# Gates of the rest projection: multiplied by GpSimd from a copy in SBUF instead of by VectorE from the bank

## The edit

ScalarE writes the Tanh as before and then copies the same bank to a new tile `raw`, one slot for each of the two gates; this copy frees the bank. GpSimd makes the gate from SBUF alone in two instructions, the Tanh times `raw`, then plus `raw`. VectorE has no gates any more. GpSimd clears the solve's tiles between the gates instead of ahead of everything: two at the start, the others behind the gates of the tile in which the group's store begins.

```diff
@@ -705,6 +705,7 @@
         qk = [ph.sb(f"qk{i}", [P, 1024]) for i in range(2)]
         junk = ph.sb("junk", [P, 1024])
         gains = ph.sb("gains", [P, 5])
+        raw = ph.sb("raw", [P, 2, 512])
         ident = ph.sb("ident", [P, P])
         qs = ph.sb("qs", [P, 3, 16])
         al = [ph.sb(f"al{i}", [P, B, B]) for i in range(2)]
@@ -713,7 +714,7 @@
         tm = ph.banks("tm", 4)
         tr = ph.banks("tr", 2)
         s = {n: ph.sem(n) for n in (
-            "w2", "w3", "w4", "const", "gains_ready", "u_in0", "u_in1", "tm_ready", "tm_act", "tm_dve", "qk_sq", "qk_sum", "qk_mean", "qk_root",
+            "w2", "w3", "w4", "const", "gains_ready", "u_in0", "u_in1", "tm_ready", "tm_act", "gated", "gate_step", "qk_sq", "qk_sum", "qk_mean", "qk_root",
             "qkn", "tr_ready", "tr_evac", "tok_stored0", "tok_stored1", "qk_stored0", "qk_stored1", "al_in0", "al_in1", "cleared", "step", "solved",
             "turned", "stored")}
         block = ph.ctx.enter_context(nc.Block())
@@ -752,7 +753,7 @@
             def store_tok(t):
                 sp.wait_ge(s["tm_act"], 5 * t + 3)
                 sp.dma_start(v_v[t], tok_out[t % 2][:, 0, :]).then_inc(s[f"tok_stored{t % 2}"], 16)
-                sp.wait_ge(s["tm_dve"], 2 * t + 2)
+                sp.wait_ge(s["gated"], 2 * t + 2)
                 for i in range(2):
                     sp.dma_start(g_v[i][t], tok_out[t % 2][:, 1 + i, :]).then_inc(s[f"tok_stored{t % 2}"], 16)
 
@@ -798,12 +799,26 @@
 
         @block.gpsimd
         def _(pool):
-            for j in range(NJ):
+            def clear(j):
                 if j >= 2:
                     pool.wait_ge(s["stored"], 256 * (j - 1))
                 nc.gpsimd.memset(tt[j % 2][:, :, :], 0.0).then_inc(s["cleared"], 1)
                 pool.wait_ge(s["cleared"], 2 * j + 1)
                 nc.gpsimd.memset(tt[j % 2][:, :, :].rearrange("p s t -> p (s t)")[:, ::B + 1], 1.0).then_inc(s["cleared"], 1)
+
+            def gate(t, u):
+                pool.wait_ge(s["tm_act"], 5 * t + u + 1)
+                out = tok_out[t % 2][:, u - 2, :]
+                nc.gpsimd.tensor_tensor(out, out, raw[:, u - 3, :], ALU.mult).then_inc(s["gate_step"], 1)
+                pool.wait_ge(s["gate_step"], 2 * t + u - 2)
+                nc.gpsimd.tensor_tensor(out, out, raw[:, u - 3, :], ALU.add).then_inc(s["gated"], 1)
+            clear(0)
+            clear(1)
+            for t in range(NT):
+                for u in (3, 4):
+                    gate(t, u)
+                if t - 1 in finished and finished[t - 1] + 2 < NJ:
+                    clear(finished[t - 1] + 2)
 
         @block.scalar
         def _(act):
@@ -847,7 +862,10 @@
                             act.wait_ge(s[f"tok_stored{t % 2}"], 48 * (t // 2))
                         nc.scalar.copy(tok_out[t % 2][:, 0, :], tm[n % 4][:, :]).then_inc(s["tm_act"], 1)
                     else:
-                        nc.scalar.activation(tok_out[t % 2][:, u - 2, :], tm[n % 4][:, :], ACT.Tanh, scale=0.5).then_inc(s["tm_act"], 1)
+                        nc.scalar.activation(tok_out[t % 2][:, u - 2, :], tm[n % 4][:, :], ACT.Tanh, scale=0.5)
+                        if t:
+                            act.wait_ge(s["gated"], 2 * t + u - 4)
+                        nc.scalar.copy(raw[:, u - 3, :], tm[n % 4][:, :]).then_inc(s["tm_act"], 1)
                 root(t)
 
         @block.vector
@@ -893,25 +911,16 @@
                 st.settle()
                 nc.vector.tensor_tensor(qk_v3, qk_v3, qs[:, 2, :].unsqueeze(2).to_broadcast([P, 16, DA_DIM]), ALU.mult).then_inc(s["qkn"], 1)
 
-            def gate(t, u):
-                n = 5 * t + u
-                dve.wait_ge(s["tm_act"], n + 1)
-                nc.vector.scalar_tensor_tensor(tok_out[t % 2][:, u - 2, :], tok_out[t % 2][:, u - 2, :], 1.0, tm[n % 4][:, :],
-                                               ALU.add, ALU.mult).then_inc(s["tm_dve"], 1)
-
             dve.wait_ge(s["const"], 96)
             for h in range(DA_HEADS):
                 nc.vector.tensor_scalar(gains[:, h:h + 1], gains[:, h:h + 1], DA_DIM ** -0.5 / SLOPES[h], None, ALU.mult).then_inc(s["gains_ready"], 1)
             for t in range(NT):
                 if t:
-                    gate(t - 1, 4)
                     qk_norm(t - 1)
                 solve(3 * t)
                 solve(3 * t + 1)
                 qk_sums(t)
                 solve(3 * t + 2)
-                gate(t, 3)
-            gate(NT - 1, 4)
             qk_norm(NT - 1)
 
         @block.tensor
@@ -936,10 +945,7 @@
                     if t == 0 and u >= 2:
                         pe.wait_ge(s[f"w{u}"], 16)
                     if n >= 4:
-                        if (n - 4) % 5 < 3:
-                            pe.wait_ge(s["tm_act"], n - 3)
-                        else:
-                            pe.wait_ge(s["tm_dve"], 2 * ((n - 4) // 5) + (n - 4) % 5 - 2)
+                        pe.wait_ge(s["tm_act"], n - 3)
                     for k in range(KC):
                         last = nc.tensor.matmul(tm[n % 4][:, :], uT[b % 2][:, k, half], w[:, k, at:at + 512], start=(k == 0), stop=(k == KC - 1))
                     last.then_inc(s["tm_ready"], 1)
```

## The program it belongs to

```python
def hybrid_layer(h, p_i, lam_init, prm):
    u = rmsnorm(h, prm['norm_pre'])
    proj = u @ prm['w_in']
    c = centred_conv(proj[..., :o0], prm['rw_conv_w'], prm['rw_conv_b'])
    y_rw = rwkv7_mixer(c, ...)
    y_rw = y_rw * jax.nn.silu(proj[..., o0:o1])             # gate 0
    y_da = diff_attention_mixer(proj[..., o1:o2], proj[..., o2:o3], proj[..., o3:o4], ...)
    y_da = y_da * jax.nn.silu(proj[..., o4:])               # gate 1
    h = h + jnp.concatenate([y_rw, y_da], axis=-1) @ prm['w_out']
    ...
```

## Baseline

| | |
|---|---|
| median of 3 runs | 3749.05 us (3742.22 to 3749.46) |
| the profiled execution | 3744.75 us, span 3743.0 us |
| TensorE busy, matmuls | 3479.2 us, 93% of the span |
| VectorE busy | 2335.3 us, 62% |
| ScalarE busy | 1409.3 us, 38% |
| GpSimd busy | 382.0 us, 10% |
| mean granted TensorE clock | 0.975 of full |

### Profiler output for the unedited kernel

One profiled execution on the slowest core, in us unless ns is written; L12 is line 12 of the kernel. 1 busy time (PEld: TensorE's weight loads), 2 busy tenths in 40 slices (PEclk: granted clock), 3 DMA queues, 4 the chain that ended last, 5 costly groups with the idle time before them and its releaser, 6 DMA issues. The chain is left out here.

```text
span 3743.0 us, 56377 instructions
## 1 busy us (share of the span) xinstructions
PE 3479.2 (93%) x21081; PEld 2281.9 (61%) x21081; DVE 2335.3 (62%) x4283; ACT 1409.3 (38%) x2572; POOL 382.0 (10%) x679
## 2 busy tenths in 40 slices
PE   7999998799999997999999986899999959999998
PEld 5788886344444446777777773566777634444444
DVE  3555555799999944566665655777777734444443
ACT  3445444132332322222222204566666622323322
POOL 0343333000000002222222200000000000000000
PEclk9999999899999998999999998999999979999999
DMA  4353435522222224433333352300000041222121
GB/s 145 134 163 116 138 120 174 184 73 102 100 101 92 84 87 131 132 116 106 107 107 107 107 164 79 96 11 14 11 14 11 12 185 54 80 80 80 59 74 44
DMA packets 307944, 355.04 MB, mean 95 GB/s; under 512 B 122380, under 2 KB 234712, under 8 KB 305312
## 3 DMA queue, kind: packets, MB, share of 16 engines
q1 hardware_dynamic: 294304, 341.82, 27.8%
q10 hardware_dynamic: 13440, 10.49, 0.9%
HBM read 194.95 MB, written 157.29 MB: 94 GB/s over the span
## 5 line engine op out<-in xcount | busy, mean ns | idle before, releaser
L595 PE MATMUL cv_pj<-cv_uT,w 128*128 128x257 f32 (+1 forms) x2240 | 503.3, 382 | 0.0
L595 PEld LDWEIGHTS cv_pj<-cv_uT,w 128*128 128x128 f32 (+1 forms) x2240 | 410.4, 186 | 89.1 <-issue 21.8
L1592 PE MATMUL at_g<-at_kT,at_qz 64*128 64x512 f32 x1088 | 303.6, 634 | 30.8 <-DMA at_kT<-scratch_q_kT 25.5
L875 DVE TENSOR_TENSOR rs_tt<-rs_tt,rs_tmp 128x63 f32<-128x63 f32 (+31 forms) x315 | 288.9, 917 | 10.8
L873 DVE TENSOR_TENSOR rs_tmp<-rs_tt,rs_al 128x63 f32<-128x63 f32 (+31 forms) x315 | 284.2, 902 | 15.6 <-DMA rs_al<-scratch_ablk 6.0
L1615 PEld LDWEIGHTS at_pb<-at_v,at_attT 128*128 128x128 f32 x2176 | 249.8, 192 | 64.6 <-issue 47.0
L1544 DVE CUSTOM_DVE_ANT_0 at_sca<-at_g,at_nd 128x1024 f32<-128x1024 f32 (+1 forms) x144 | 167.8, 1166 | 183.5 <-PE at_g L1592 183.0
L1863 PE MATMUL fn_gb<-fn_wg,fn_hT 128*128 128x512 f32 x640 | 278.0, 592 | 1.7 <-ACT fn_hT L1722 1.7
L1863 PE MATMUL fn_hb<-fn_wo,fn_mixT 128*128 128x512 f32 x640 | 279.4, 594 | 0.3 <-ACT fn_mixT L1722 0.3
L1615 PE MATMUL at_pb<-at_v,at_attT 128*128 128x128 f32 x2176 | 265.1, 279 | 13.0 <-ACT at_attT L1502 13.0
L944 PE MATMUL rs_tm<-w,x_pair 128*128 128x512 f32 x480 | 214.1, 604 | 32.4 <-DMA rs_gains<-in_da_k_norm_dram 19.8
(11 more groups left out here) (256 smaller groups left out, 5773.7 us busy)
## 6 DMA issues: line engine op xcount, KB each, us to landing
un_pk<-scratch_packs SPq DMA_DIRECT2D x80, 640.0 KB, 3.9
scratch_packs<-cv_pk SPq DMA_DIRECT2D x19, 2048.0 KB, 6.7
w<-in_w_in_dram SPq DMA_DIRECT2D x6, 2048.0 KB, 12.0
x_pair<-in_x_dram SPq DMA_DIRECT2D x20, 512.0 KB, 3.6
scratch_uT<-cv_uT SPq DMA_DIRECT2D x5, 2048.0 KB, 7.9
scratch_ablk<-cv_ab SPq DMA_DIRECT2D x80, 128.0 KB, 3.6
rs_al<-scratch_ablk SPq DMA_DIRECT2D x5, 2048.0 KB, 8.9
scratch_gate<-rs_tok_out SPq DMA_DIRECT2D x40, 256.0 KB, 2.4
```

What stands on the lines that cost most here:

```text
L595: last = nc.tensor.matmul(pj[n % 3][0:r, 0:HALF], w[:, c, m * P:m * P + r], uT[b % 2][:, c, HALF * hf:HALF * hf + HALF], start=(c == 0), s ...
L875: last = nc.vector.tensor_tensor(target, target, part, ALU.add)
L1592: last = nc.tensor.matmul(gb[m][:, c * 512:(c + 1) * 512], qz[par][rows, h, :], kT[rows, h, at:at + 512], start=True, stop=True)
```

## Measured

Change in run time: +1.0%.

The changed kernel takes 3783.16 us (median; 3780.83 to 3784.66) beside 3745.64 us for the kernel before in the same comparison: ratio 1.010, 95% interval 1.0082 to 1.0117. It is slower by 37.5 us. The forecast was 3732 us, faster, in a range of 3724 to 3750 us.

A forecast was written before the change was run, and what follows sets the result against it. TensorE was taken to bound the rest projection: 16.8 us of waits and perhaps some 2 us of clock dips go, 1 to 2 us come at the stage's end, net about 17 us, 3749 to 3732 us, range 3724 to 3750 us.

The forecast's parts named there:

- What bounds the stage: Rest projection: TensorE sets the end; its only waits are nine, 16.8 us in all, for banks VectorE's gate has not freed.
- ScalarE's 40 extra copies: Rest projection: 40 copies of 0.586 us, 23 us, on an engine mostly waiting for TensorE; none expected on the path.
- The gain of the handover: TensorE in the rest projection: 16.8 us of waits go, and some 2 us of clock dips may go too.
- The price at the end of the stage: Last gate costs 0.59 + 2 x 1.3 us for 0.68 us, query stores queue behind; 1 to 2 us after overlap.
- VectorE needs about 637 us and keeps pace: To the solve's end: 35 gates, 24 us, leave VectorE's 661 us; eighteen tiles of TensorE take about as long.
- The contention: In the solve: GpSimd's SBUF reads and writes might hold up VectorE; a mild stretch would eat the gain only in part.
- the rival: GpSimd's 104 us all stop VectorE: solve ends 80 us later, stage some 60 us, 3810 us; slower had chance 0.08.
- The slack of a tile: Rest projection: the normed queries and keys that VectorE still owes TensorE have a tile of slack, a tile being about 36 us.

## Looking back

### Why the prediction was wrong

The main cause: GpSimd's 80 gate instructions each read two SBUF tiles, and while they run, VectorE's two-input instructions of the solve stand. The solve's 630 instructions take 637.6 us for 573.1 us, +64.6 us before rounding, while VectorE was relieved of only about 24 us of gates up to the end of the solve (35 of 683 ns; 22.5 us as busy time, since neighbours overlap a little). VectorE becomes the engine that sets the stage's end. With GpSimd's instructions cut to one column and all else as in the change, the kernel takes 3716.4 us; with them at full width, 3783.16 us. By the ratios to the kernel before (0.9926 and 1.010) that is 65 us, and the next stage's first load moves by as much, from 1391.4 to 1456.4 us: 28 us of gain (26 us by the medians) becomes 37.5 us of loss. The same reads added to the old kernel, on data that nothing waits for, cost 56 us; 114 us of GpSimd writes cost nothing.

Step by step:

- **What bounds the stage: right.** TensorE set the end before, and its only waits were 16.8 us for VectorE's gates. Those waits are gone after the change. (A wait of 2.9 us for the last transposes, behind the solve, was there before as well.)
- **ScalarE's 40 extra copies are not on the path: right, as far as runs show it.** With the copy made and the gates left to VectorE, the kernel is 11 us faster than before (ratio 0.9971), not slower.
- **The gain of the handover, 16.8 us of waits and 2 us of clock: right in kind, too small.** It is worth 28 us where nothing disturbs VectorE. The windows below hold all 1760 matmuls of the stage, before, in the changed kernel and with GpSimd's gates on one column (window, its length, TensorE's busy time, granted clock, DMA share, GB/s):

```profile
675.00:1412.00 737.00, 714.21 (x1760) 0.99 0.28 99
675.00:1453.00 778.00, 726.68 (x1760) 0.97 0.27 94
675.00:1387.00 712.00, 706.26 (x1760) 1.00 0.29 103
```

  Between its first and its last matmul of the stage TensorE stands idle for 19.8 us before and for 3.4 us with one column, and its matmuls take 714.2 and 706.3 us. The waits that go are worth 16.4 us. Of the 8 us of matmuls, 1.3 us lie in the first few of the stage, ahead of any gate; the rest, about 6.6 us, were slower matmuls around the waits, where the forecast had 2 us. Waits and matmuls together are 24.4 us, and the next stage begins 23.8 us earlier in the profile. The rest of the gain arises behind this stage, in work that is the same in both kernels; its cause is not shown.
- **The price at the end of the stage, 1 to 2 us for the last gate and the stores behind it: not measured by itself.**
- **VectorE needs about 637 us and keeps pace: this is the step that failed.** It subtracted the gates and left the solve's instructions at their old lengths. They went from means of 902 and 917 ns to 999 and 1025 ns. The solve's last step began at 1391.5 us, where it was 1345.3 us before and 1325.5 us with one-column gates.
- **The contention was named and then argued away, from rows that could not bear on it.** The argument was that in the convolution projection a two-input VectorE instruction (L504) stayed within 665 to 686 ns while GpSimd ran 76 and more instructions of 1.3 us. But none of these 20 instructions has a GpSimd instruction beside it in the timeline, and the nearest is 3.9 us away; both engines worked in the same stage, but not at the same moment at these places. The trace of the kernel before did hold the answer, in the same stage, at L448 and L450. L450 of the kernel before (min/median/max ns), and a place where it meets GpSimd:

```profile
L450 DVE SCALAR_TENSOR_TENSOR cv_vr<-cv_win,table,cv_vr x40: 750/752/1558, 58.2 to 635.3; 128x512 f32<-128x512 f32 x40
...
153.30 1.18 POOL L176 TENSOR_TENSOR cv_pk<-cv_vr,cv_up 128x512 f32<-128x512 f32 x1
153.49 1.53 DVE L448 SCALAR_TENSOR_TENSOR cv_vr<-cv_win,table,cv_vr 128x512 f32<-128x512 f32 x1 [5.32 <-ACT cv_vr L317]
154.44 1.63 POOL L176 TENSOR_TENSOR cv_pk<-cv_ak,cv_dn 128x512 f32<-128x512 f32 x1
155.06 1.55 DVE L450 SCALAR_TENSOR_TENSOR cv_vr<-cv_win,table,cv_vr 128x512 f32<-128x512 f32 x1
```

  A maximum of twice the median, and at those places a GpSimd instruction that reads, itself at 1.63 us, where such instructions take about 1.2 us alone. That was the price to put into the sum: about 0.8 us of VectorE for each. The 35 gates ahead of the end of the solve are 70 such instructions; by this row that is an estimate of 56 us put on VectorE, against 24 us taken off.
- **The size that the rival was given (the stage 60 us later, 3810 us) was too large, in the right direction.** It took all 104 us of GpSimd's time as lost. Measured, 64.6 us are lost in the solve: 8 of the 80 instructions fall behind its end, and a lengthened instruction of the solve loses 0.95 us (median) of the 1.26 us that GpSimd's takes alone.

How a late VectorE reaches TensorE: VectorE makes the mean of tile t behind part of the solve; ScalarE's root waits for it (336.1 us in all, 31.4 us before), and ScalarE's copies of the next tile's banks stand behind the root; TensorE runs out of free banks (24.5 us) or waits for the normed tile (20.3 us). Of the 24.5 us, 19.9 us end half a microsecond behind ScalarE's copy of a solved group, 7.3 us long, which stands between the late root and the banks. The longest wait, up to 997.0 us, on ScalarE:

```profile
987.41 0.22 ACT L836 ACTIVATE rs_qs<-rs_qs 128x16 f32<-128x16 f32 x1 [24.99 <-DVE rs_qs L905]
...
989.10 7.33 ACT L845 COPY rs_al<-rs_tt 128x4096 f32<-128x4096 f32 x1
996.30 1.11 ACT L854 COPY rs_qk<-rs_tm 128x512 f32<-128x512 f32 x2
```

The waits are not the whole loss. The stage is 41.5 us longer on TensorE than before: 29.1 us are idle time (48.9 us for 19.8 us) and 12.5 us are slower matmuls (726.7 us for 714.2 us). The granted clock fell to 0.50 of full, 1.2 of 2.4 GHz, for six stretches of 6.8 us up to 1440 us, each of which begins within one of the six longest waits there (3.4 to 6.9 us); before there were two of 3.4 us, and with GpSimd's gates on one column none.

The slack of a tile that the forecast counted on was used up by 920 to 940 us: up to 920 us TensorE is busy without a break in the changed kernel, and from 960 to 1000 us it is busy for 31.6 of 40 us.

In the Trainium skill, the page "SBUF — State Buffer", section "Who interferes with whom", says that a VectorE instruction with two SBUF inputs contends with a GpSimd instruction that reads SBUF, and not with one that only writes it. The runs here agree in both halves: +62.3 us of solve beside the added reads, none beside the added writes. By that rule the stretch belonged into the sum; its size had to come from rows. The same page of the Trainium skill, section "SBUF: two separate sides", calls the port pair an exclusive lock that the first to start holds for the whole instruction, while the other fully blocks. The timeline comes near to that: VectorE takes 2.17 to 2.33 us for 1.22 us beside instructions that take 1.26 us alone. But the loss is mostly smaller than GpSimd's whole instruction, 0.95 us for 1.26 us and 0.41 us for 0.72 us in the median.

### What to carry to other kernels

Before work goes from VectorE to GpSimd, look at what both read. If GpSimd's instructions read SBUF and VectorE's have two SBUF inputs, count most of GpSimd's lone time as lost on VectorE (here 0.95 us beside an instruction of 1.26 us, 0.41 us beside one of 0.72 us, nothing beside one of 0.19 us), and move the work only where VectorE has that slack; here 24 us were taken off and 65 us put on. To judge contention from a trace, search for instructions that overlap in time: the maximum beside the median of one line, then the timeline at that place. A narrow spread proves nothing unless the two engines met. And a handover to an engine that has slack (ScalarE's copy that frees the bank) can be worth having without the rest of the change: here 9 to 11 us, 6 us of it in the stage itself. What TensorE then still waited for ScalarE, 11.7 us, came right behind ScalarE's copies of 7.2 and 7.4 us in its order; whether placing these elsewhere gains more was not tried.

### What the runs showed of the hardware

- Two-input instructions of VectorE and reading instructions of GpSimd take turns, to the cost of both: VectorE 1.22 to 2.17 us, GpSimd 1.26 to 2.13 us, in the timeline of the changed kernel. GpSimd is held up even where VectorE loses nothing: its gate instructions on one column take 0.19 us at the least and up to 1.18 us beside the solve, whose sum stays at 573.0 us.
- VectorE's reduction, which has one SBUF input, is not touched: that at 750.60 us runs beside a GpSimd gate for 1.1 us and takes 1.22 us, and all twenty lie within 1219 to 1221 ns. The product of the norms, which has two SBUF inputs, goes from at most 1.227 us before to as much as 1.924 us. VectorE's gate of the kernel before, which reads one input from SBUF and one from PSUM, was met by the added GpSimd reads four times and took 0.69 us there, as elsewhere (0.68 to 0.69 us).

```profile
L903 DVE TENSOR_REDUCE rs_qs<-rs_junk x20: 1219/1220/1221, 705.4 to 1425.3; 128x16 f32<-128x1024 f32 x20
...
L912 DVE TENSOR_TENSOR rs_qk<-rs_qk,rs_qs x20: 1224/1224/1924, 724.2 to 1447.1; 128x1024 f32<-128x1024 f32 x20
```

- The cost grows with the length of GpSimd's reading instruction and not only with their number: with one of GpSimd's two instructions per gate left out 30.0 us, with both on half the columns 29.0 us, with both at full width 64.6 us, and with both on one column nothing.
